# A hybrid encoder layer on eight cores: loads at the start in the order of use, one array per weight buffer, two groups in the first blocks, and the last norm by tiles

### What does this kernel compute?

```python
def swiglu(h, w_gate, w_up, w_down):
    return (jax.nn.silu(h @ w_gate) * (h @ w_up)) @ w_down

x = x + 0.5 * swiglu(rms_norm(x, ffn1_norm), ffn1_w_gate, ffn1_w_up, ffn1_w_down)   # 1024 -> 2752 -> 1024
u = rms_norm(x, mix_norm) @ w_in            # 512 Fourier columns, 512 of q, 128 of k, 128 of v
f_out = fourier_mixer(u[..., :512], fnet_w, fnet_b)
a_out = gqa_attention(...)                  # 8 query heads of 64, 2 key and value heads, 2-D rotary
x = x + jnp.concatenate([f_out, a_out], axis=-1) @ w_out
x = x + 0.5 * swiglu(rms_norm(x, ffn2_norm), ffn2_w_gate, ffn2_w_up, ffn2_w_down)
return rms_norm(x, final_norm)
```

### What does the change do?

On the host, each group's gate, up and down weights are laid out as they lie in SBUF, so that each buffer is one array with one long run per partition; group 0 becomes one load for gate and up and two for down, and `w_in` and `w_out` become one or two loads. The semaphores of gate and up are parted from those of down. At the start, the gain and the first block of x are issued first; group 1 is loaded once group 0's gate and up are in, x blocks 1 to 3 once group 1's are in, and group 2 after the last of x. Each of the first four blocks goes through groups 0 and 1 before the next block is normed. `down` is now one tag per tile. At the end of the second sequence block 1's last norm moves behind the down products of blocks 1 and 2, block 2's into the last `gate_up`, and block 3's is done tile by tile between the tiles of the last down product.

```diff
-    def down(self, s, which, gi, tb):
+    def down(self, s, which, gi, tb, between=((), (), (), ())):
...
-        self.put("dn", s, which, gi, tb)
+            self.put("dn", s, which, gi, 4 * tb + tt)
+            for tag in between[tt]:
+                self.put(*tag)
...
     def build(self):
         self.put("setup")
+        self.put("gain", 0, 1)
         for b in range(4):
             self.put("xload", 0, b)
-            if b == 0:
-                self.put("gain", 0, 1)
-                self.put("gain", 0, "m")
+        self.put("gain", 0, "m")
+        prev = None
         for b in range(4):
             for part in range(4):
                 self.norm_tiles(0, 1, b, part)
             self.turn_block(0, 1, b)
             self.gate_up(0, 1, 0, b)
-            if b:
-                self.down(0, 1, 0, b - 1)
+            if prev:
+                self.down(0, 1, *prev)
+            self.gate_up(0, 1, 1, b)
+            self.down(0, 1, 0, b)
+            prev = (1, b)
...
+            if not more:
+                self.gate_up(s, 2, LAST, 2, (s, "f", 0))
+                self.down(s, 2, LAST, 1)
+                self.down(s, 2, LAST, 2)
+                for part in range(4):
+                    self.norm_tiles(s, "f", 1, part)
+                self.gate_up(s, 2, LAST, 3, (s, "f", 2))
+                self.down(s, 2, LAST, 3, [[("sq", s, "f", T), ("rs", s, "f", 3, T)] + ([("y", s, "f", T - 1)] if T > 12 else [])
+                                          for T in range(12, 16)])
+                self.put("y", s, "f", 15)
+                continue
...
+                        elif b == 1:
+                            w.wait_ge(*after("wgtA", (0, 1, 1, "up")))
...
-                pool.dma_start(out=wg, in_=gate[:, 0:128].rearrange("(c p) f -> p c f", p=128)).then_inc(*tick("wgtS", (s, which, 0, 0), 16))
...
+                pool.dma_start(out=view(60, 6), in_=short_d[which][:, 0:3072]).then_inc(*tick("wgtS", (s, which, 0, "up"), 16))
+                pool.dma_start(out=wd[:, 0, :], in_=short_d[which][:, 3072:4096]).then_inc(*tick("wdnS", (s, which, 0, 0), 16))
+                pool.dma_start(out=wd[64:128, 1, :], in_=short_d[which][64:128, 4096:5120]).then_inc(*tick("wdnS", (s, which, 0, "all"), 16))
...
-                pool.dma_start(out=wg, in_=wgate_d[which][:, f0:f0 + 512].rearrange("(c p) f -> p c f", p=128)) \
...
+                pool.dma_start(out=view(o, 8), in_=group_d[which][gi - 1, 0]).then_inc(*tick("wgt" + wsem(gi), (s, which, gi, 0), 16))
+                pool.dma_start(out=view(o + 8, 8), in_=group_d[which][gi - 1, 1]).then_inc(*tick("wgt" + wsem(gi), (s, which, gi, "up"), 16))
+                pool.dma_start(out=view(o + 16, 8), in_=group_d[which][gi - 1, 2]).then_inc(*tick("wdn" + wsem(gi), (s, which, gi, "all"), 16))
...
+                    w.wait_ge(*after("wgtS", (0, 1, 0, "up")))
+                    group(0, 1, 1)
...
+                elif kind == "dn" and tag[1:] == (0, 1, 0, 3):
+                    w.wait_ge(*after("xio%d" % (SLOTS[0][3] * 4 + 3), ("in", 0, 15)))
                     group(0, 1, 2)
...
-                        w.wait_ge(*after(wsem(gi), (s, which, gi, "all")))
+                        w.wait_ge(*after("wgt" + wsem(gi), (s, which, gi, "up")))
...
+                    steps = [(dh, ci) for dh in range(2) for ci in range(n_c)]
+                    if T % 4 == 0:
+                        steps.sort(key=lambda u: (u[1] == n_c - 1, u))
+                    for dh, ci in steps:
...
+                        w.wait_ge(*after("act", (s, which, gi, T // 4, ci)))
+                        w.wait_ge(*after("wdn" + wsem(gi), (s, which, gi, "all")))
```

More of the change, by code:

```diff
@@ L151, in down @@
                 self.give(("dn", s, which, gi, 4 * tb + tt, dh))
-        self.put("dn", s, which, gi, tb)
+            self.put("dn", s, which, gi, 4 * tb + tt)
+            for tag in between[tt]:
+                self.put(*tag)
     def middle_groups(self, s, which, first):
         prev = first
-        for gi in range(1, LAST):
+        for gi in range(first[0] + 1, LAST):
             for tb in range(4):
@@ L293, in build @@
             self.gate_up(0, 1, 0, b)
-            if b:
-                self.down(0, 1, 0, b - 1)
+            if prev:
[3 more added lines that the diff above has]
+            prev = (1, b)
         for s in range(NSEQ):
-            prev = self.middle_groups(s, 1, (0, 3))
+            prev = self.middle_groups(s, 1, (0, 3) if s else (1, 3))
             self.gate_up(s, 1, LAST, 0)
@@ L427, in build_program @@
     g_d = {n: dt_in(n, [1, D]) for n in ("ffn1_norm", "mix_norm", "ffn2_norm", "final_norm")}
[L428 to L432, removed]
+    group_d = {1: dt_in("ffn1_groups", [5, 3, 128, 4096]), 2: dt_in("ffn2_groups", [5, 3, 128, 4096])}
+    short_d = {1: dt_in("ffn1_short", [128, 5120]), 2: dt_in("ffn2_short", [128, 5120])}
+    winq_d = dt_in("w_in_heads", [128, 6144])
+    winf_d = dt_in("w_in_fourier", [128, 4096])
+    wout_d = dt_in("w_out_rows", [128, 8192])
     fnetw_d = dt_in("fnet_w", [4, 128, 128])
@@ L445, in build_program @@
     tags, bank_of = plan.tags, plan.bank
+    tag_set = set(tags)
     with ExitStack() as st:
@@ L494, in weight_views @@
                     view(o + 16, 8).rearrange("p (c f) -> p c f", c=4))
-        wsem = lambda gi: "wgtS" if gi == 0 else ("wgtA" if gi % 2 else "wgtB")
+        wsem = lambda gi: "S" if gi == 0 else ("A" if gi % 2 else "B")
         actb = [view(48 + 4 * j, 4).rearrange("p (c t) -> p c t", c=4) for j in range(2)]
@@ L529, in build_program @@
         for tag in tags:
-            if tag[0] == "rs":
-                order[tag[1:]] = len(order)
+            if tag[0] == "rs" and tag[1:4] not in order:
+                order[tag[1:4]] = len(order)
         turn_of = lambda s, n, T: order[(s, n, T // 4)]
@@ L574, in sync_program @@
                             w.wait_ge(*after("cw", 1))
+                        elif b == 1:
+                            w.wait_ge(*after("wgtA", (0, 1, 1, "up")))
                         sp.dma_start(out=xtile(s, T), in_=x_d[s * S + T * 128:s * S + (T + 1) * 128, :]) \
                             .then_inc(*tick(name, ("in", s, T), 16))
-                    if s == 0 and b == 0:
+                    if s == 0 and b == 3:
                         sp.dma_start(out=alt[:], in_=alt_d).then_inc(*tick("alt", 0, 16))
@@ L651, in short @@
             def short(s, which):
-                wg, wu, wh, wd = weight_views(0)
+                wd = weight_views(0)[3]
                 if which == 2:
@@ L656, in short @@
                     w.wait_ge(*after("dn", (s - 1, 2, 0, NT - 1, 1)))
-                gate, up, down = wgate_d[which], wup_d[which], wdown_d[which]
-                pool.dma_start(out=wg, in_=gate[:, 0:128].rearrange("(c p) f -> p c f", p=128)).then_inc(*tick("wgtS", (s, which, 0, 0), 16))
[L659 to L665, removed]
+                pool.dma_start(out=view(60, 6), in_=short_d[which][:, 0:3072]).then_inc(*tick("wgtS", (s, which, 0, "up"), 16))
+                pool.dma_start(out=wd[:, 0, :], in_=short_d[which][:, 3072:4096]).then_inc(*tick("wdnS", (s, which, 0, 0), 16))
+                pool.dma_start(out=wd[64:128, 1, :], in_=short_d[which][64:128, 4096:5120]).then_inc(*tick("wdnS", (s, which, 0, "all"), 16))
             def group(s, which, gi):
-                wg, wu, _, wd = weight_views(gi)
                 if gi > 2:
@@ L675, in group @@
                     w.wait_ge(*after("dn", (s - 1, 2, LAST if gi == 1 else LAST - 1, NT - 1, 1)))
-                f0 = GROUPS[gi][0][0]
-                pool.dma_start(out=wg, in_=wgate_d[which][:, f0:f0 + 512].rearrange("(c p) f -> p c f", p=128)) \
[L678 to L682, removed]
+                o = 24 * ((gi + 1) % 2)
+                pool.dma_start(out=view(o, 8), in_=group_d[which][gi - 1, 0]).then_inc(*tick("wgt" + wsem(gi), (s, which, gi, 0), 16))
+                pool.dma_start(out=view(o + 8, 8), in_=group_d[which][gi - 1, 1]).then_inc(*tick("wgt" + wsem(gi), (s, which, gi, "up"), 16))
+                pool.dma_start(out=view(o + 16, 8), in_=group_d[which][gi - 1, 2]).then_inc(*tick("wdn" + wsem(gi), (s, which, gi, "all"), 16))
             for tag in tags:
@@ L689, in pool_program @@
                     pool.memset(eps[:], EPS).then_inc(*tick("const", 1))
+                    w.wait_ge(*after("wgtS", (0, 1, 0, "up")))
+                    group(0, 1, 1)
+                elif kind == "xload" and tag[1:] == (0, 3):
                     pool.dma_start(out=setup_w, in_=fnetw_d.rearrange("g c d -> c g d")).then_inc(*tick("fnetw", 0, 16))
-                    group(0, 1, 1)
+                elif kind == "dn" and tag[1:] == (0, 1, 0, 3):
+                    w.wait_ge(*after("xio%d" % (SLOTS[0][3] * 4 + 3), ("in", 0, 15)))
                     group(0, 1, 2)
@@ L699, in pool_program @@
                     w.wait_ge(*after("dn", (s, 1, LAST - 1, NT - 1, 1)))
[L700 to L708, removed]
```

(86 more changed lines are left out.)

### What did one profiled run look like?

How to read it: one execution, slowest core, us unless ns; L and a number is a source line. 1 busy time by engine, 2 the same in 40 slices (tenths; PEclk the granted TensorE clock), 3 DMA queues, 4 the chain that set the end, 5 groups by cost and what they waited for, 6 DMA issues and landing times.

```text
span 2916.5 us, 38091 instructions; the slowest of 8 cores (2908.4 to 2916.5 us)
## 1 busy us (share of the span) xinstructions
PE 2719.3 (93%) x13048; PEld 1153.7 (40%) x13048; DVE 1399.9 (48%) x1922; ACT 955.7 (33%) x1247; POOL 239.9 (8%) x273
## 2 busy tenths in 40 slices
PE   1899999889899999999989999998889998999997
PEld 1344444443322434444434444444233233444443
DVE  1443434655445754343574434357354467343436
ACT  2211111467777311111241111126778760111113
POOL 1000001130000000000010000023100011000000
PEclk9799999999999999999989999999999999999999
DMA  9202224230211060224471211261120105022202
GB/s 206 55 1 44 44 44 44 80 68 1 59 47 41 1 123 3 42 44 60 94 191 33 44 20 25 44 112 62 17 58 30 58 1 80 8 44 44 44 1 116
DMA packets 115417, 155.45 MB, mean 53 GB/s; under 512 B 41888, under 2 KB 85280, under 8 KB 114720
## 3 DMA queue, kind: packets, MB, share of 16 engines
q0 software_dynamic: 95504, 77.21, 19.2%
q1 hardware_dynamic: 19728, 75.80, 7.3%
HBM read 200.84 MB, written 29.36 MB: 79 GB/s over the span
## 4 chain that ended last, share of the span: by engine, by line
PE 89%; DVE 5%; issue 3%; DMA 2%; ACT 1%; POOL 0%; DVEq 0%; ACTq 0%; POOLq 0%
PE pp L940 21%; PE pp L921 20%; PE pp L925 20%; PE pp L804 9%; PE pp L791 5%; PE pp L882 3%; PE pp L953 2%; PE pp L817 2%; DMA arena<-ffn_w_down 2%; PE pp L779 1%; DVE hbuf L1175 1%; PE pp L848 1%; PE pp L916 1%; PE pp L859 1%; ACT junk L998 0%
## 5 line engine op out<-in xcount | busy, mean ns | idle before, releaser
L1021 ACT ACTIVATE arena<-pp 128x512 f32<-128x512 f32 x352 | 210.4, 598 | 1560.9 <-PE pp L921 1516.2
L1199 DVE TENSOR_TENSOR arena<-pp,arena 128x512 bf16<-128x512 f32 x336 | 232.5, 692 | 932.5 <-PE pp L925 930.1
L940 PE MATMUL pp<-arena 128*128 128x512 bf16 (+1 forms) x2816 | 657.0, 382 | 22.9 <-DVE xs L1214 21.5
L921 PE MATMUL pp<-hm,arena 128*128 128x512 bf16 x2688 | 646.0, 384 | 29.7 <-DMA arena<-ffn_w_down 25.0
L925 PE MATMUL pp<-hm,arena 128*128 128x512 bf16 x2688 | 636.8, 380 | 0.0
L1057 ACT ACTIVATE arena<-pp 128x1024 bf16<-128x1024 f32 x512 | 520.4, 1025 | 164.6 <-PE pp L791 99.4
L1214 DVE SCALAR_TENSOR_TENSOR xs<-pp,xs 128x512 f32<-128x512 f32 x768 | 517.4, 690 | 104.3 <-DVE xs L1214 73.5
L940 PEld LDWEIGHTS pp<-arena 128*128 128x128 bf16 (+1 forms) x2816 | 274.1, 98 | 391.7 <-issue 90.7
L921 PEld LDWEIGHTS pp<-hm,arena 128*128 128x128 bf16 x2688 | 263.6, 99 | 352.4 <-issue 46.3
L925 PEld LDWEIGHTS pp<-hm,arena 128*128 128x128 bf16 x2688 | 263.7, 98 | 319.9 <-issue 4.9
L804 PE MATMUL pp<-arena 128*128 128x512 bf16 x1024 | 306.6, 391 | 1.1 <-DVE arena L1259 0.9
(11 more groups left out here) (96 smaller groups left out, 1305.8 us busy)
## 6 DMA issues: line engine op xcount, KB each, us to landing
arena<-ffn_w_gate POOLq DMA_DIRECT2D x20, 1024.0 KB, 13.0
arena<-ffn_w_up POOLq DMA_DIRECT2D x20, 1024.0 KB, 17.7
arena<-ffn_w_down POOLq DMA_DIRECT2D x20, 1024.0 KB, 21.9
xs<-x SPq DMA_DIRECT2D x32, 512.0 KB, 11.9
y<-xs SPq DMA_DIRECT2D x32, 512.0 KB, 4.7
park<-xs SPq DMA_DIRECT2D x24, 512.0 KB, 4.5
xs<-park SPq DMA_DIRECT2D x24, 512.0 KB, 7.0
xs<-csmat SPq DMA_DIRECT2D x4, 2048.0 KB, 11.5
```

What stands on the lines that cost most here:

```text
L921: ins = pe.matmul(bank(q), lhsT=wg[:, d, ci * 128:(ci + 1) * 128], rhs=rhs(d), start=(d == 0), stop=(d == 7))
L940: ins = pe.matmul(bank(b), lhsT=ab[lo:128, ci, cols], rhs=wd[lo:128, ci, dh * 512:(dh + 1) * 512], start=(ci == 0), stop=(ci == n_c - 1))
L1021: act.activation(out=out, in_=bank(k % 2 * 2, 64 if half else 128), func=AF.Silu).then_inc(*tick("silu", tag[1:]))
L1199: dve.tensor_tensor(out=actb[o % 2][:, ci, :], in0=bank(k % 2 * 2 + 1), in1=silub[k % 2], op=ALU.mult) \
```

### How fast was the old version?

| | before |
|---|---|
| time, median of 3 runs | 2916.32 us |
| lowest run | 2915.26 us |
| the profiled execution's own time | 2918.1 us |
| span of its slowest core | 2916.5 us (cores 2908.4 to 2916.5) |
| TensorE busy | 2719.3 us, 93% |
| VectorE busy | 1399.9 us, 48% |
| ScalarE busy | 955.7 us, 33% |
| packets of the queues | 115417, of which 41888 under 512 bytes |
| queue of the converting loads | 77.21 MB, 19.2% of the 16 engines' span |

### What happened to the run time?

Change in run time: -0.78%.

| | before | after |
|---|---|---|
| time, median | 2916.32 us (3 runs) | 2894.94 us (4 runs, 2892.93 to 2897.14) |
| ratio to before | | 0.9922, 95% interval 0.991 to 0.9934 |
| the profiled execution's slowest core | 2916.5 us | 2895.6 us (cores 2884.1 to 2895.6) |
| packets of the queues | 115417 | 31416 |

The kernel is 0.8% faster, some 22 us: a change by less than 2%, as forecast, and inside the range. Some executions of a program on eight cores are disturbed and several per cent longer; ratios here rest on undisturbed ones, and where a median would hold disturbed ones, the undisturbed times are given instead.

What follows compares the result with a forecast made beforehand. The prediction took two stretches to matter: the start, where TensorE waits for data, and the end, where VectorE and the last store follow it. 2916 - 25 (start) - 7 (end) - 2 (middle) = 2882 us, range 2864 to 2902.

Steps and rivals of the forecast that it cites:

- That between start and end whole arrays save only time that nobody waits for: Between start and end: TensorE is nearly always busy and keeps its work, so whole-array weights save only unwaited transfer time.
- The first gate matmul near 27 us: Start: with x landing in 11.9 us, the first gate matmul should come near 27 us.
- 29 in the sum: Start: the first block shifts from 54 to about 29 us, counted as a 25 us gain.
- this term: Start: the gain is the shift of the first block, 54 to about 29 us: 25 us.
- That the four norm chains stay as they are: Start: the four blocks' serial norm chains stay, with group 1's 64 matmuls (13.8 us) put between them.
- the first step: Start: loading gain, first x block and group 0's gate and up first brings the first gate matmul near 27 us.
- That group 1's weights would hardly be waited for: Start: group 1's gate and up land near 35 us, group 0's first block ends near 34: hardly a wait.
- The end, 7 us: End, around the last down product: about 3.5 us less by tiles plus 3.5 us of the gaps, 7 us.
- two gaps of 2.3 us: End: the last down product starts 2.3 us late behind a norm, a like gap one block earlier; 3.5 us gained.
- The norm by tiles: End, from the last down product's start: working by tiles saves about 3.5 us.
- The middle, 2 us: Between start and end: the change gives perhaps 2 us.
- The other side, x of blocks 1 to 3 late: Start: x comes late behind large transfers, norm chains start late, the early gain is lost: 2925 us; slower given 0.02.

### Why the prediction held, and where its steps missed

**The main cause.** The kernel is 0.8% faster (2894.9 against 2916.3 us) because the loads of the start come in the order of use, with gate and up no longer waiting for the down weights, and the first blocks take two groups each. On the median core the first gate matmul came at 37.8 us instead of 48.0, and 18.2 us were won by the time the third weight group, group 2, starts (188.7 against 206.9). With the old order of loads and the old loop, but whole arrays, the kernel was slower than before (ratio 1.0029, group 2 at 219.3 us). The new order with the old loop brought group 2 to 197.6 us, the two groups per block another 8.9 us.

The parting of the semaphores was in every kernel but the old one, so no run has its share alone. The trace of the kernel before bounds it: group 0's gate and up weights had all landed at 41.9 us in the median, 6.8 us before the first gate matmul (4.5 to 9 on the single cores), which waited for the down weights under the same semaphore. An estimate from these rows is that up to some 6 of the 10 us at the first gate matmul could have been had by that alone.

**That between start and end whole arrays save only time that nobody waits for** held. They cut the packets from 115417 to 31416 and the converting loads' share of the DMA engines from 19.2% to 15.9%, while from group 2 to the last group's third block the median core gained 1.2 us. At the two ends they are not idle: the new order with the weights in pieces took 7.4 us more (2900.5 against 2893.1), by GpSimd's wait described below, and as long as the kernel after (2892.9) once that wait was moved; with the old order of loads and the old loop the whole arrays made the kernel slower than before; and at the end they cost 2.4 us, also below.

**The first gate matmul near 27 us,** 29 in the sum, was the step that failed: it came at 37.8. The forecast assumed that x of the first block lands in the 11.9 us that an x tile takes by the page before. In the kernel before that figure held for these very tiles: on its slowest core they took 5.8, 6.9, 10.5 and 12.1 us, and the block was in at 15.2 us in the median. In the kernel after, the last of the four took 24.06 us on the slowest core, to 28.05. With group 1 held until the block was in, it was in at 20.6 us instead of 27.8 and the first gate matmul came at 32.1; with the weights in pieces it was in at 16.9. So a transfer time measured beside small pieces was carried over to a kernel in which long weight loads run beside it. The other end of the term was off too: 54 us was the first gate matmul of the latest core, and the median core had it at 48.0. Of the 15 us that this term lacks against its 25, some 6 are that and some 9 the late block.

The queues from 0 to 40 us (q1 holds SyncE's loads, x above all, q0 GpSimd's weight loads; packets, MB written to SBUF, share of the 16 engines), before and then after:

```profile
q1 hardware_dynamic: 2993, 8.61, 77.2%
q0 software_dynamic: 3005, 0.64, 21.3%
```

```profile
q0 software_dynamic: 1245, 4.44, 67.9%
q1 hardware_dynamic: 1048, 3.42, 27.5%
```

While both queues have much to do they pass the same number of packets: from 20 to 35 us before 1111 and 1109, from 5 to 15 us after 314 and 296. With small pieces that left x nearly the whole of the engines (8.61 MB against 0.64); with long ones the weights take two thirds. The Trainium skill, DMA: Bandwidth & Descriptors, section "Queues, rings and completion order", says that each engine goes round between the queues it has work for, a packet at a time. If the packets of the profile are those of that rule, the trace agrees in these stretches. It is not the whole account of the late tile: from 20 to 30 us q1 passed only 20 packets, the rest of x's first block, beside 228 of q0, and why those few came so slowly is open.

**That the four norm chains stay as they are** failed too, in the other direction. The three gaps ahead of the transposes of blocks 1 to 3 shrank from 9.2, 4.1 and 4.1 us to 2.8, 2.8 and 3.2 (core 4). A down product now follows block 0, and a block ends on an up product, under which ScalarE already does the next block's squares. With the old loop alone the gap ahead of block 1 was 9.2 us again and the ratio 0.9956. This gave back much of what the first step lacked: 10.2 us from the first matmul and 8 from the rest stand against the forecast of 25 from the first alone. The forecast had no term for it, so that the time came within 13 us of the 2882 forecast is in part luck.

**That group 1's weights would hardly be waited for** held: TensorE's waits of the kernel after, from 0 to 220 us, name no weight transfer.

**The end, 7 us,** was mis-sized: with the old tail alone put back the kernel took 2894.6 to 2895.6 us, and its last stretch was 1 us longer. The forecast took 3.5 us of two gaps of 2.3 us as gained. Both stayed, because each comes from two norms that VectorE has ahead of the adds, and the new order of tags keeps such a pair before the first and the last down product. Behind it VectorE's 8 adds (0.69 us each) and 4 norms (1.28 us each) set the pace, with ScalarE's squares and GpSimd's roots between them: from the last matmul to the end it is 13.5 us on the slowest core, where it had been 15.5. The norm by tiles, forecast at 3.5 us, gained more than is seen in the time: the last 2.4 us of the kernel after are spent when the last store has landed, on GpSimd's closing DRAIN. That drain takes 7.12 us with whole arrays and 2.14 with the weights in pieces, where the same tail takes 11.1 us from the last matmul to the end.

**The middle, 2 us,** came out at 1.2. No run isolated it.

**The other side, x of blocks 1 to 3 late,** cost the slowest core of this kernel nothing, but its mechanism is real and near. With the old order of loads block 1 waited 25.1 us. With pieces, or with x ahead of group 1, the last tile of x landed at 69 to 70 us on the slowest core and 10 to 15 us of idle TensorE stood ahead of block 1, by a way that the forecast did not see: GpSimd waits for that tile before it issues group 2, and the reciprocal root of block 1 stands behind it in GpSimd's queue. In the kernel after, on its slowest core, that wait ended at 59.96 us, and GpSimd, done with the three issues behind it, stood idle for 2.6 us before the root was wanted at 64.28. On two other cores there was nothing to spare: on core 6 block 1's squares were done at 59.2 us, the wait ended at 60.90, the root started at 62.68, and the gap was 5.8 us instead of 2.7; on core 7 it was 5.1. With the wait moved behind block 3's root both variants were rid of the gap, and the one with x first had group 2 at 182.8 us, 5.9 us ahead of the kernel after.

### What carries over to other kernels?

Give the first tile its own time on the queues. A transfer's duration holds beside the transfers that it was measured with: the last tile of the first block took 12 us beside small pieces and 24 beside long ones. Before loads are made longer, look for what shares the engines with them: here longer weight loads, with the old order and loop, made the kernel slower. When a median and the slowest core differ at the start, add up from one of them. And a wait put ahead of a load also holds whatever that engine computes next; look up what stands behind it in the queue.

### What did the runs show that was not expected?

- Where both had much to do, two queues of very different transfers passed packets in equal number (1111 and 1109 from 20 to 35 us before), so their bytes went by packet size: 4.04 MB of x against 0.22 of weights in that stretch.
- GpSimd's closing DRAIN took 7.12 us in every kernel with whole-array weights and the new tail, 2.14 with the weights in pieces, 8.44 with the arrays and the old tail, and 3.16 in the kernel before. With the arrays and the new tail it ended the kernel, 2.4 us behind the last store's landing; why the loads change it is open.
- A converting load cost about twice the engine time per MB written: in the first 40 us of the kernel after, 67.9% of 16 engines for 4.44 MB against 27.5% for 3.42 MB, that is 98 against 51 engine-us per MB. It reads four bytes for each two that it writes.
- The first eight gate matmuls of the kernel after, at 38.11 us behind a start with nothing but transposes, took 3.57 us, and eight of them at 45.41 us 1.73, though the granted clock is listed as 1.00 from 30 to 40 us and 0.99 from 40 to 50. Either that record misses a slow stretch or something else slowed the matmuls; no run settles it.
